# Fifteen pairs of gate tiles in a block of seven-product sums, and the samples' attention moved beside the second projection

**Trace summary.** How to read it: one execution, slowest core, us unless ns; L and a number is a source line. 1 busy time by engine, 2 the same in 40 slices (tenths; PEclk the granted TensorE clock), 3 DMA queues, 4 the chain that set the end, 5 groups by cost and what they waited for, 6 DMA issues and landing times.

```text
span 1920.7 us, 34572 instructions
## 1 busy us (share of the span) xinstructions
PE 1878.5 (98%) x14365; PEld 1754.3 (91%) x14365; DVE 1138.9 (59%) x1679; ACT 579.8 (30%) x798; POOL 837.5 (44%) x704
## 2 busy tenths in 40 slices
PE   6999999999999999999999999999999999999997
PEld 5779999999898999999999999999999999987775
DVE  4468875888567778777776578878111411153333
ACT  4334442332333433343333221112222411132223
POOL 2220005556554554555454344445665444344442
PEclk9999999999999999999999999999999999999999
DMA  9993436343544223332333333173775665544333
GB/s 341 373 286 105 116 117 165 105 109 96 149 146 142 73 76 94 92 83 71 98 79 97 114 89 89 46 242 111 194 244 168 199 207 177 166 148 140 104 106 132
DMA packets 332903, 273.04 MB, mean 142 GB/s; under 512 B 9291, under 2 KB 275719, under 8 KB 331479
## 3 DMA queue, kind: packets, MB, share of 16 engines
q1 hardware_dynamic: 317055, 236.69, 41.3%
q10 hardware_dynamic: 10624, 18.06, 3.2%
q0 software_dynamic: 5120, 16.77, 2.6%
HBM read 255.16 MB, written 16.80 MB: 142 GB/s over the span
## 4 chain that ended last, share of the span: by engine, by line
PE 88%; DVE 4%; DMA 2%; issue 2%; ACT 2%; POOL 1%; SPq 0%; DVEq 0%; ACTq 0%; POOLq 0%
PE acc L1830 59%; PE ps L2374 9%; PE ps L1880 3%; PE acc L1880 3%; PE ps L1843 1%; PE acc L1814 1%; PE ps L2150 1%; PE ps L2025 1%; PE ps L2166 1%; PE ps L2138 1%; POOL wlo L604 1%; PE ps L2315 1%; PE acc L2365 1%; PE ps L2071 1%; PE ps L2213 1%
## 5 line engine op out<-in xcount | busy, mean ns | idle before, releaser
L604 POOL TENSOR_TENSOR wlo<-raw,whi 128x512 fp32r<-128x512 f32 (+1 forms) x556 | 716.4, 1318 | 863.0 <-ACT whi L725 862.9
L1830 PE MATMUL acc<-act_hi,whi 128*128 128x260 f32 (+1 forms) x3040 | 655.0, 291 | 5.2 <-DVE act_lo L1168 2.6
L1830 PE MATMUL acc<-act_hi,wlo 128*128 128x260 f32 (+1 forms) x3040 | 643.0, 287 | 0.0
L1830 PE MATMUL acc<-act_lo,whi 128*128 128x260 f32 (+1 forms) x3040 | 642.3, 287 | 0.0
L1830 PEld LDWEIGHTS acc<-act_hi,whi 128*128 128x128 f32 x3040 | 477.1, 189 | 25.0 <-issue 16.8
L725 ACT CAST whi<-raw 128x2048 fp32r<-128x2048 f32 (+1 forms) x139 | 251.7, 1811 | 804.8 <-PE acc L1830 580.9
L1830 PEld LDWEIGHTS acc<-act_lo,whi 128*128 128x128 f32 x3040 | 476.0, 188 | 0.7
L1830 PEld LDWEIGHTS acc<-act_hi,wlo 128*128 128x128 f32 x3040 | 475.8, 188 | 0.0
L2374 PE MATMUL ps<-whi,act_hi 128*128 128x512 f32 x256 | 101.7, 397 | 0.0
L2374 PE MATMUL ps<-whi,act_lo 128*128 128x512 f32 x256 | 101.1, 395 | 0.0
L2374 PE MATMUL ps<-wlo,act_hi 128*128 128x512 f32 x256 | 101.0, 394 | 0.0
(11 more groups left out here) (371 smaller groups left out, 2871.5 us busy)
## 6 DMA issues: line engine op xcount, KB each, us to landing
raw<-in_w_in SPq DMA_DIRECT2D x91, 1024.0 KB, 5.8
ring<-in_w_ada SPq DMA_DIRECT2D x32, 1024.0 KB, 10.7
raw<-in_w_a_proj SPq DMA_DIRECT2D x16, 1024.0 KB, 8.0
gate_unit<-in_w_ada SPq DMA_DIRECT2D x16, 1024.0 KB, 7.0
raw<-in_w_out SPq DMA_DIRECT2D x16, 1024.0 KB, 5.1
raw<-in_w_in SPq DMA_DIRECT2D x28, 512.0 KB, 5.1
raw<-in_w_b_proj SPq DMA_DIRECT2D x16, 512.0 KB, 3.9
big<-mb_dram SPq DMA_DIRECT2D x5, 1040.0 KB, 9.0
```

Source lines behind the costliest of these rows:

```text
L604: return nc.gpsimd.tensor_tensor(wlo[p][:, a:b], raw[p][:, a:b], whi[p][:, a:b].bitcast(F32), ALU.subtract)
L1830: last = mm(o, w, x[:, k, s], start=(k == 0 and n == 0), stop=(k == kt - 1 and n == 2))
```

**Starting point.**

| what | value |
|---|---|
| median time | 1921.31 us |
| profiled execution: its own time | 1922.5 us |
| profiled execution: its span | 1920.7 us |
| TensorE (PE) busy | 1878.5 us, 98% |
| weight loads (PEld, beside PE) | 1754.3 us, 91% |
| VectorE (DVE) busy | 1138.9 us, 59% |
| GpSimd (POOL) busy | 837.5 us, 44% |
| ScalarE (ACT) busy | 579.8 us, 30% |
| PE share of the chain that ended last | 88% |
| memory traffic | 273.04 MB, 142 GB/s on average |

**Computes.**

```python
z = h @ w_in                                   # h: normed, conditioned tokens
q, k, v, qi, ki, wi, ga, u, gb, ma, mb = parts(z)
# samples: 2048 keys in a paged cache plus their own; the best 256 by an indexer's score are attended to
score = einsum('bqh,bqhs->bqs', wi, relu(einsum('bqhd,bsd->bqhs', qi, ki_all)))
_, idx = lax.top_k(score, 256)
k_sel, v_sel = paged_rows(cache_k, page_table, k, idx), paged_rows(cache_v, page_table, v, idx)
attn = gathered_attention(q, k_sel, v_sel)
pool = (causal_window_means(u) - u) @ w_pool * s_pool      # per channel group, windows 2, 4, 8, 16
a = (attn * silu(ga)) @ w_a_proj
b = (pool * silu(gb)) @ w_b_proj
m = sigmoid(ma) * a + sigmoid(mb) * b
y = rms(x + gate * (m @ w_out))
```

**Modification.**

1. The block of sums takes 15 pairs: four of gb, five of mb and six of ma. For gb, VectorE makes the whole gate (tanh + 1, times the product) before it is stored.
2. Stage D has eight u tiles and four remaining ma tiles ("fill"); the gb gates come back from memory; the pooling steps stand between and after the tiles.
3. Stage F1 is gone. The samples' attention stands between the half tiles of stage E, a sample every three halves.
4. The best keys are found on 128 partitions of 129 scores: a search for the 256th score over two bits at a time, one step beside each head, counted with a small TensorE product; in stage D the chosen places are listed by 17 rounds on 129 scores and the rows looked up through memory.
5. Of a sample's own key and value one row is written in place of whole broadcast tiles.

```diff
-N_A, N_B, N_C, N_D, N_E, N_F1, N_F2, N_G = 3, 12, 14, 30, 38, 46, 52, 60
-A_TILES = 12
-B_PAIRS = (KT - PLAIN) // 2
-PAIRS = B_PAIRS + (KT - A_TILES) // 2
+FILL = 4
+TAIL_TILES = 8 + FILL
+N_A, N_B, N_C, N_D, N_E, N_F2, N_G = 3, 12, 14, 30, 36, 44, 52
+G_PAIRS, B_PAIRS, A_PAIRS = 4, (KT - PLAIN) // 2, (KT - FILL) // 2
+PAIRS = G_PAIRS + B_PAIRS + A_PAIRS
+KEYS = P + 1
...
+    def pair_tile(i, x):
+        if i < G_PAIRS:
+            return C_GB, GB_ROW, 2 * i + x
+        i -= G_PAIRS
+        if i < B_PAIRS:
+            return C_MB, MB_ROW, PLAIN + 2 * i + x
+        return C_MA, MA_ROW, FILL + 2 * (i - B_PAIRS) + x
+    def tail_tile(n):
+        return (Q_D + n // 2, n % 2) if n < TAIL_TILES else (Q_E + (n - TAIL_TILES) // 2, n % 2)
+    def sample_slot(s):
+        n, r = divmod(s - 1, 3)
+        return (n + 1, r) if s else (0, 0)
...
+        def gate_product(i, x):
+            dve.wait_ge(S("gate_ready"), 2 * i + 2 - x)
+            v.scalar_tensor_tensor(gate_tanh[x][:], gate_tanh[x][:], -1.0 if x else 1.0, gate_out[x][:], ALU.add, ALU.mult
+                                   ).then_inc(S("gate_made"), 1)
...
+        def count_over(bounds):
+            wide = [P, 3, KEYS]
+            step(v.tensor_tensor(over[:], scores[:].unsqueeze(1).broadcast_to(wide),
+                                 bounds.unsqueeze(2).broadcast_to(wide), ALU.is_ge))
+            v.tensor_reduce(count3, over[:], AX.X, ALU.add).then_inc(S("count_ready"), 1)
+        def two_bits(n):
+            step(v.tensor_scalar(reached, ps[:, 3, 0:3], float(TOPK_S), None, ALU.is_ge))
+            step(v.tensor_reduce(gain, reached, AX.X, ALU.add))
+            step(v.tensor_tensor(gained, gain, step_unit[:, bass.ds(n, 1)], ALU.mult))
+            step(v.tensor_tensor(found, found, gained, ALU.bitwise_or))
...
-            step(v.max(max8[0:NB], a))
-            if not first:
+            if first:
+                dve.wait_ge(S("tables_landed"), 14 * 16)
+                count_over(first_candidates)
+            else:
                 prob_low(h)
-            step(v.max_index(idx8[:], max8[0:NB], a))
-            chain.count(v.tensor_copy(idxS[:, bass.ds(8 * h, 8)], idx8[:]))
-            step(v.match_replace(a, max8[0:NB], a, TAKEN))
+                dve.wait_ge(S("total_ready"), h)
+                if second:
+                    first_bits()
+                else:
+                    two_bits(h - 2)
+                next_candidates(h - 1)
+                count_over(candidates.bitcast(F32))
...
+        def totals(hp1):
+            pe.wait_ge(S("pt_dve"), hp1)
+            pe.wait_ge(S("count_ready"), hp1)
+            mm(ps[:, 3, 0:3], same_sample, count3, start=True, stop=True).then_inc(S("total_ready"), 1)
...
-            tile(Q_C + h, 1, N_C + h)
+            tile(Q_C + h, 1, N_C + h, between=lambda part: totals(h) if part == 1 else None)
+            pe.wait_ge(S("count_ready"), h + 1)
             values(h)
...
-        for n in range(KT):
-            tile(Q_E + n // 2, n % 2, N_E + n // 2, kt=8, hi_=pool_hi, lo_=pool_lo,
-                 parts=S("pool_ready") if n == 0 else None)
-            if n in (3, 5, 7, 9):
-                corr_product((n - 3) // 2)
-            if n == 10:
-                corr_columns()
+        for n in range(1, TAIL_TILES):
+            tile(*tail_tile(n), N_D + n // 2, between=lambda part: between_tail(n, part),
+                 spent=S("act_spent") if n == TAIL_TILES - 1 else None)
+            if n < 8:
+                state_columns(n)
+            if 2 <= n < 9:
+                last_rows(n - 1)
+            if 2 <= n < 10:
+                mix(n - 2)
+            if n >= 10:
+                corr_product(2 * n - 20)
+                corr_product(2 * n - 19)
...
-        tile(Q_F1, 0, N_F1, hi_first=True, between=lambda part: sample_steps(0, part))
-        for n in range(1, A_TILES):
-            tile(Q_F1 + n // 2, n % 2, N_F1 + n // 2, between=lambda part: sample_steps(n, part),
-                 spent=S("act_spent") if n == A_TILES - 1 else None)
+        def sample_steps(s):
+            n, r = sample_slot(s)
+            if s == 0:
+                corr_columns()
+            if r == 0 and 0 <= n - 3 < NB:
+                sample_columns(n - 3)
+            if r == 0 and 0 <= n - 1 < NB:
+                keys_T(n - 1)
+            if r == 1 and 0 <= n - 2 < NB:
+                sample_prob_T(n - 2)
+            if r == 2 and 0 <= n - 2 < NB:
+                sample_values(n - 2)
+            if r == 2 and 0 <= n - 1 < NB:
+                sample_logits(n - 1)
+        for m in range(KT):
+            tile(*tail_tile(TAIL_TILES + m), N_E + m // 2, kt=8, hi_=pool_hi, lo_=pool_lo,
+                 parts=S("pool_ready") if m == 0 else None, between=lambda part: sample_steps(2 * m + part))
...
+        pe.wait_ge(S("attS_ready"), NB + 1)
         tile(Q_F2, 0, N_F2, parts=S("att_split"))
```

More of the change, by code:

```diff
@@ L162, in build @@
     xs = at("xs", A1, [NB, D])
-    scoreS = at("scoreS", A1, [NB, PAST + 8])
+    scoreS = at("scoreS", A1, [NB, PAGES, KEYS])
     ys = at("ys", A1, [NB, D])
+    rank_consts = at("rank_consts", A1, [P, RANK_CONSTS])
+    scores = at("scores", A1 + 2656, [P, KEYS])
+    over = at("over", A1 + 3200, [P, 3, KEYS])
+    place = at("place", A1 + 4768, [P, KEYS])
+    places = at("places", A1 + 5312, [P, LIST])
+    list_rows = at("list_rows", A1 + 5856, [P, LIST], U32)
+    first_of = at("first_of", A1 + 6400, [P, P])
+    below_chosen = at("below_chosen", A1 + 6912, [P, P])
+    list_of = at("list_of", A1 + 7424, [P, P])
+    step_bits = at("step_bits", A1 + 7936, [P, 48], U32)
+    rank_bits = at("rank_bits", A1 + 8128, [P, 16], U32)
+    rank = at("rank", A1 + 8192, [P, 16])
     A2 = A1 + 8256
@@ L339, in build @@
     GATES_LANDED = 16 * (PAIRS + 2)
+    GATES_STORED = 16 * (PAIRS + PLAIN // 2)
+    GB_BASE = [STAGE_ADA[5 + x] for x in range(2)]
+    STATE_LANDED = 16 * (STAGE_ADA[7] + 1)
+    ATT_GROUPS = ((0, 4), (4, 8), (8, 12), (12, 14), (14, 16))
     def block_landed(i):
@@ L518, in _ @@
[L518 to L532, removed]
+        def load_corr(i):
+            if i >= 2:
+                sp.wait_ge(S("corr_mm"), i - 1)
+            landed = stage_landed[7] if i % 2 else S("weights_landed")
+            sp.dma_start(corr_unit[i % 2][:].rearrange("p (k n) -> p k n", n=512), quarter(w_in, i, C_MB)
+                         ).then_inc(landed, 16)
@@ new lines, in load_mb, with load_att @@
+        def load_mb(g):
+            sp.dma_start(big2[:, 4 * g:4 * g + 4, :],
+                         mb_dram[MB_ROW + 4 * g:MB_ROW + 4 * g + 4].rearrange("e p n -> p e n")
+                         ).then_inc(bulk_landed[g], 16)
+        def load_att(g):
+            a, b = ATT_GROUPS[g]
+            sp.dma_start(act_raw[:, a:b, 0:SEQ], att_dram[a:b].rearrange("k p n -> p k n")
+                         ).then_inc(stage_landed[g], 16)
+        for n in range(4):
+            load_tail(n)
+        sp.wait_ge(S("att_stored"), HEADS * 16)
@@ new lines, in _ @@
+        sp.wait_ge(S("attn_evac"), HEADS + 1)
+        sp.dma_start(state[:], t["state_pool"][0].rearrange("b s c -> (b s) c")).then_inc(stage_landed[7], 16)
+        sp.dma_start(wpool[:], t["w_pool"][0].rearrange("g (c p) d -> p g c d", p=P)).then_inc(S("weights_landed"), 16)
+        for x in range(2):
+            sp.wait_ge(gate_stored[x], GATES_STORED)
+        load_gate_back(0)
+        load_gate_back(1)
+        sp.dma_start(out["pool_s"][:, 0:STATE - 1, :], t["state_pool"][0, :, 1:STATE, :]).then_inc(S("out_pool"), 16)
@@ new lines, in _ @@
+        for n in range(4, TAIL_TILES):
+            load_tail(n)
+            if n >= 6:
+                load_gate_back(n - 4)
+            if n in (6, 8, 10):
+                store_pool((n - 6) // 2)
+        load_tail(TAIL_TILES)
+        store_pool(3)
+        load_corr(0)
+        sp.wait_ge(S("mix_mm"), 8)
+        load_corr(1)
+        load_mb(2)
+        load_tail(TAIL_TILES + 1)
+        load_corr(2)
+        load_corr(3)
+        load_tail(TAIL_TILES + 2)
+        load_tail(TAIL_TILES + 3)
@@ new lines, in _ @@
+        sp.wait_ge(S("corr_mm"), 5)
+        load_mb(3)
+        for m in range(4, KT):
+            load_tail(TAIL_TILES + m)
+            if m in (4, 6, 8):
+                sp.wait_ge(S("act_spent"), 3 + (m - 2) // 2)
+                load_att((m - 4) // 2)
+            if m == 5:
+                load_mb(1)
+            if m == 9:
+                sp.wait_ge(unit_done[1], Q_E)
+                load_att(3)
+            if m == 7:
+                load_mb(0)
+            if m == 13:
+                sp.wait_ge(S("sa_T"), NB)
+                load_att(4)
@@ L533, in _ @@
         load(Q_F2, 0, cols(w_a, 0))
         load(Q_F2, 1, cols(w_a, P))
[L535 to L541, removed]
+        for x in range(2):
+            sp.wait_ge(unit_done[x], Q_F2)
+            sp.wait_ge(gate_stored[x], GATES_STORED + 16 * (FILL // 2))
@@ L543, in load_gate_bias @@
```

(271 more changed lines are left out.)

475 lines of the change are left out of this document (189 added, 286 removed).

**After the run.** Slower: a run takes 1.7% more time than it did.

The kernel after the change takes 1954.59 us (median of four runs, 1949.53 to 1958.88) against 1921.87 us before in the same session. The ratio is 1.017, with a 95% interval of 1.0155 to 1.0185: about 33 us slower, where 19 us faster was forecast. The profiled execution after has a span of 1950.1 us, 29.4 us longer than the profiled one before.

A forecast was written before the change was run, and what follows sets the result against it. TensorE was taken to bound the kernel wherever the change acts. 1921.3 - 23.6 (eight more pairs) + 5 (count products) = 1903 us, new waits set against old; predicted 1902 us, range 1887 to 1915.

The forecast's parts named there:

- the price of the count products: Inside TensorE's stream: some 18 small count products, at 274 ns of a small product, add 5 us.
- allowance for new waits: Around the pooling and sample chains: as much new waiting as the first-gate stage's 2.5 us for gathered keys that goes.
- strongest way to slower: Sample chain misses its 11 us, eight samples wait 2.5 us each, count products hold 16 heads 1 us each: 1939 us; slower 0.05.
- the terms of the sum: Whole kernel: 1921.3 - 23.6 for pairs + 5 for count products = 1903 us, new waits set against old.
- VectorE's search is off the path: Best-key search: VectorE's search on bits itself is off the path, so it has no time in the sum.
- The pairs: Pooling branch and attention merge: sixteen gate tiles become eight more pairs, 20.1 us each in place of 23.0, saving 23.6 us.
- VectorE had time for the pairs' sums: Block of sums: a pooling pair's two extra vector operations fit into VectorE's idle third; it was busy 40 of 60 us.
- The samples beside the second projection: Half-depth tiles: each sample's 2.3 us on TensorE stays; a tile and a half plus its own work takes 11 us.
- GpSimd has time for the gathers: Per sample's 11 us: GpSimd does three low parts and four gathers, 8 us, so it keeps up.

**Why the prediction was wrong.**

**The main cause of the loss is one wait in TensorE's stream.** In each of 15 heads a small count product stood at the middle of a gate tile and waited 2.6 us for a signal of VectorE, 39.2 us in all; behind five of the waits the granted clock fell to 0.50, 7.4 us more. Together that is 46.6 of the 53.9 us that the head loop grew by. With nothing changed but the product's place, a quarter tile later, the kernel took 1902.45 us in place of 1954.59 us (1921 us before the change), and TensorE had no idle time in the loop. With the product left in its place and let wait for a signal that VectorE raises 2.5 us earlier, it took 1907.29 us.

**The step that failed is the price of the count products.** The prediction took them at the length of a small product, 5 us for some 18 of them, and gave the waits of these products nothing in its sum; its allowance for new waits was for the pooling and sample chains. As work 5 us was about right: placed well, the products cost 27.97 - 27.72 = 0.25 us a head. But here a product with a wait cost the time until its signal, not its length. The prediction did name held-up heads as its strongest way to slower, at 1 us a head; measured, a head grew from 27.72 to 30.80 us, by 3.1 us, before the clock's share. The clock stood in no term. With the product moved, the terms of the sum come out: 23.3 us gained, 4.8 us added by the search, 1902.45 us where 1902 was forecast.

**It could have been read from the trace before.** There the same signal, the end of the low parts, came at 788.5 us in the head whose gate tile began at 777.5 us, with the first operation of a round on the scores, 2.28 us, ahead of it on VectorE:

```profile
777.54 0.48 PE L1830 MATMUL acc<-act_hi,whi 128*128 128x260 f32 x2
...
784.67 2.28 DVE L1477 MAX8 misc<-scoreS 8x8 f32<-8x2049 f32 x1
...
788.18 0.28 DVE L1466 TENSOR_TENSOR prob_lo<-ps,prob_hi 128x128 fp32r<-128x128 f32 x1
```

Half a tile is 5.8 us (and about 0.2 us to get going), so by this estimate TensorE is there at 783.5. Signal minus arrival is 5.0 us; without the operation on the scores, which the change takes away, 2.7 us. Measured were 2.6 us in the changed kernel, and in the kernel before, given only this wait, 74.0 us in 15 heads, 4.9 us each.

**"VectorE's search is off the path" was right as to its work, but no row was given for it.** VectorE's busy time fell from 321 to 251 us over 15 heads, but a busy time says nothing of when, within a head, a signal is raised. The search's own chain, from the product to the new counts, took about 3 us and fitted both behind the half tile and behind three quarters of it.

**The pairs were right.** Eight more pairs for sixteen plain tiles were to save 23.6 us (8 x 2.9 is 23.2; the slip is small). With the search left out of the heads the kernel took 1897.65 us against 1920.94, 23.3 us less. In the changed kernel the eight pairs made the stretch up to the head loop 160.4 us longer, 20.05 us a pair where 20.1 was forecast, and all stretches outside the head loop together were 24.5 us shorter. VectorE had time for the pairs' sums: in a stretch of the block it was busy for 48 of 60 us, and TensorE never idled.

**The samples beside the second projection were right too.** Between the head loop and the output projection TensorE's waits sum to 7.7 us, none of them for the gathers; in the kernel before they sum to 8.9 us, 2.5 us of them for gathered keys. The waits now (waiter, what released it, us in total, times, longest):

```profile
PE ps L2375 <- issue: 3.1, 1, 3.1
PE acc L2055 <- POOL wlo L693: 2.2, 2, 1.6
PE ps L2416 <- DVE sstage L1800: 2.2, 1, 2.2
PE ps L2438 <- DVE s_back L1809: 0.2, 1, 0.2
```

The first of these lines stood with the same 3.1 us in the kernel before. The last two, 2.4 us, are new waits of the pooling chain, for which 2.5 us had been allowed. A sample took 11.0 us in the chain, from 1449.31 to 1460.32 us, as forecast: GpSimd has time for the gathers, and the sample's chain fits.

**What to carry to other kernels.**

An instruction put into the stream of the engine that bounds a kernel is priced by two numbers: its length, and the time from the engine's arrival to the signal that it waits for. Here some slow clock came on top, 7.4 us beside 39.2 us of waits. The second number is read from a timeline of the kernel before, by walking the other engine's queue up to the operation that raises the signal; the busy share of that engine doesn't tell it. A semaphore that happens to cover the needed order (here the end of unrelated low parts) can be the late one: look for an earlier signal that covers it too, or move the instruction behind the signal.

**What was not expected of the hardware.**

Short waits cost clock here as well as time. With waits of 2.6 us between long busy stretches the granted clock fell to 0.50 for about 3 us in 5 of 15 heads; with waits of 5.0 us the half tile behind was slow in all 15 heads, 7.3 to 8.8 us in place of 5.75, and this made 29.4 of the 103.4 us lost. How often the clock falls is not fixed: of the four executions of the changed kernel, the two that took 1957 and 1959 us had a mean granted clock of 0.989 and 0.988, and the two of 1950 and 1952 us had 0.992.

VectorE's part of the chain is longer where GpSimd works beside it. The same addition of 128x520 numbers takes 0.70 us in the four key tiles, where GpSimd ran no low parts beside it, and 1.74 us in the heads beside GpSimd's low parts; in the indexer's key tile, which also has low parts beside it, it takes 1.64 us. In the head whose wait was shown, a copy of 8 columns took 0.87 us and ended at 931.23, as GpSimd's operation did (931.20). From the trace of the run with the product a quarter later:

```profile
678.08 0.70 DVE L1358 TENSOR_TENSOR kT<-kT,swp 128x520 f32<-128x520 f32 x1
```

```profile
914.10 5.92 POOL L693 TENSOR_TENSOR wlo<-raw,whi 128x512 fp32r<-128x512 f32 x4 [4.65 <-ACT whi L824]
```

```profile
914.20 1.75 DVE L1358 TENSOR_TENSOR qiT<-qiT,swp 128x520 f32<-128x520 f32 x1
```

The Trainium skill, GPSIMD Engine Reference, Specifications, says that GpSimd's SBUF interfaces are shared with VectorE, with contention for VectorE operations that have two SBUF inputs or run in a two-port mode. The additions, with both inputs in SBUF, agree: 0.70 against 1.75 us. This stood in the kernel before as well (1.75 us for the same addition), so it may explain a part of why the signal is late, not the difference between the kernels. No run took it away, so the cause is not shown.
